# Two memory-value blocks moved within TensorE's order of the attention stage

**Trace summary.** The page is one execution under the profiler, slowest core; times in us unless marked ns, Lnnn a source line. Parts: engine busy times, 40 slices in busy tenths (PEclk is TensorE's granted clock), DMA queues, the critical chain, the costliest instruction groups (busy, mean ns, idle before and its releaser), DMA issues.

```text
span 720.1 us, 16094 instructions
## 1 busy us (share of the span) xinstructions
PE 611.8 (85%) x6076; PEld 449.4 (62%) x6076; DVE 396.9 (55%) x646; ACT 300.0 (42%) x560; POOL 77.5 (11%) x66
## 2 busy tenths in 40 slices
PE   3999999779799899999994399999999998879800
PEld 3988886678688788856783256655565654545500
DVE  3988213778845942450485634663726464644358
ACT  5964225397612534450112042643426345334232
POOL 1003500300000510000000610000000000000054
PEclk9999999989979999999997599999999999898955
DMA  9954733211332074174329539899999999999063
GB/s 292 361 119 163 247 117 93 31 60 59 121 97 76 1 245 164 59 245 164 118 87 374 211 102 348 298 399 397 399 398 376 398 397 398 398 396 372 22 229 128
DMA packets 89063, 161.25 MB, mean 224 GB/s; under 512 B 16705, under 2 KB 36289, under 8 KB 89025
## 3 DMA queue, kind: packets, MB, share of 16 engines
q1 hardware_dynamic: 82752, 139.78, 54.4%
q0 software_dynamic: 3776, 13.64, 5.5%
q10 hardware_dynamic: 2496, 7.34, 2.8%
HBM read 147.10 MB, written 13.63 MB: 223 GB/s over the span
## 4 chain that ended last, share of the span: by engine, by line
PE 52%; DVE 13%; SPq 9%; DMA 9%; issue 7%; ACT 7%; DVEq 1%; ACTq 1%; POOL 0%; POOLq 0%
PE psum L1984 10%; PE psum L1669 9%; PE psum L1671 9%; PE psum L1670 9%; SPq L562 9%; PE psum L2007 5%; DMA land<-in_w_up_e 4%; PE psum L1883 2%; PE psum L1867 2%; DVE wring L1100 2%; DMA x_rows<-xres 2%; PE psum L1993 2%; DVE xres L1135 1%; PE psum L1679 1%; DMA scr<-in_wk_mem 1%
## 5 line engine op out<-in xcount | busy, mean ns | idle before, releaser
L1984 PE MATMUL psum<-scr,kvm 128*32 128x256 f32 x2560 | 152.7, 390 | 10.8 <-DVE kvm L1601 9.8
L1984 PEld LDWEIGHTS psum<-scr,kvm 128*32 128x32 f32 x2560 | 81.4, 112 | 65.1 <-issue 17.3
L1100 DVE TENSOR_TENSOR wring<-stage,wring 128x1024 fp32r<-128x1024 f32 x42 | 52.3, 1275 | 94.8 <-ACT wring L695 94.6
L1582 DVE COPY scr<-land 128x2048 f32 x60 | 72.0, 1219 | 30.6 <-DMA land<-in_w_up_e 14.7
L2007 PE MATMUL psum<-scr,qs 128*32 128x256 f32 x1280 | 77.1, 381 | 3.6 <-issue 1.5
L1669 PE MATMUL psum<-actT,wring 128*128 128x512 f32 (+1 forms) x192 | 71.9, 375 | 3.5 <-DVE actT L1151 3.5
L1670 PE MATMUL psum<-actT,wring 128*128 128x512 f32 (+1 forms) x192 | 71.3, 371 | 0.0
L1671 PE MATMUL psum<-actT,wring 128*128 128x512 f32 (+1 forms) x192 | 71.3, 371 | 0.0
L1004 ACT ACTIVATE scr<-land 128x2048 f32 x30 | 57.2, 1907 | 19.8 <-PE psum L1984 10.8
L695 ACT ACTIVATE wring<-stage 128x1024 fp32r<-128x1024 f32 x42 | 42.9, 1061 | 52.6 <-PE psum L1671 36.7
L2007 PEld LDWEIGHTS psum<-scr,qs 128*32 128x32 f32 x1280 | 41.3, 110 | 31.7 <-issue 7.2
(11 more groups left out here) (262 smaller groups left out, 957.6 us busy)
## 6 DMA issues: line engine op xcount, KB each, us to landing
land<-in_w_gate_e SPq DMA_DIRECT2D x60, 512.0 KB, 11.5
land<-in_w_up_e SPq DMA_DIRECT2D x60, 512.0 KB, 11.8
land<-in_w_down_e SPq DMA_DIRECT2D x30, 1024.0 KB, 13.0
stage<-in_w_in SPq DMA_DIRECT2D x10, 512.0 KB, 5.2
moe_rows<-kvm ACTq DMA_DIRECT2D x40, 128.0 KB, 4.9
scr<-in_wk_mem SPq DMA_DIRECT2D x4, 1024.0 KB, 11.9
moe_rows<-qs POOLq DMA_DIRECT2D x8, 512.0 KB, 6.2
stage<-in_wv_mem SPq DMA_DIRECT2D x8, 512.0 KB, 4.5
```

The source lines that it names most:

```text
L1100: eng.tensor_tensor(wring[:, w % RING, 1, s], landed(w, h), wring[:, w % RING, 0, s].bitcast(F32), ALU.subtract).then_inc(w_lo, 1)
L1582: eng.tensor_copy(scr[:, i, :], land[:, bass.ds(((e + 1) & 1) * 6 + i, 1), :] .rearrange("p a n -> p (a n)")).then_inc(w_copied[i], 1)
L1984: i = eng.matmul(psum[j * GW:(j + 1) * GW, 2 + g % 2, 0:CB], xgT[:, k, gx * GW:(gx + 1) * GW], scr[:, k // 2, s:s + CB], start=k == 0, sto ...
```

**Timings so far.**

| | before |
|---|---|
| median of 3 runs | 725.38 us (723.65 to 730.56) |
| profiled execution | 722.2 us, span 720.1 us |
| TensorE busy | 611.8 us (85%) |
| VectorE busy | 396.9 us (55%) |
| ScalarE busy | 300.0 us (42%) |
| mean granted TensorE clock | 0.934 |

**Task.**

```python
# window attention, per chunk of 64 queries against 128 keys, with a learned sink per head
scores = einsum('bcqkgd,bcjkd->bkgcqj', qc, kb) * HEAD_DIM ** -0.5
m = maximum(max(scores), sink); p = exp(scores - m)
probs = p / (sum(p) + exp(sink - m))
out = einsum('bkgcqj,bcjkd->bcqkgd', probs, vb)
...
y_mix = concatenate([rms_norm(y_att), rms_norm(y_lru)]) @ w_out
x = layer_norm(ALPHA * x + y_mix)
...
v = mem @ wv        # "memory values": used only by the cross-attention that follows
```

**Modification.** Only the list ATTENTION is changed. The second memory-value block goes ahead of the first probability transposes, and the fourth goes behind the third ones. The PSUM groups get their banks by the new list. The programs of ScalarE and VectorE stay as they are: ScalarE still reads the fourth block ahead of the third transposes.

```diff
-ATTENTION = [("mv", 0), ("S", 0), ("S", 1), ("PT", 0), ("mv", 1), ("mv", 2), ("S", 2), ("O", 0), ("PT", 1),
-             ("mv", 3), ("O", 1), ("S", 3), ("PT", 2), ("O", 2), ("out", 0), ("PT", 3), ("out", 1), ("O", 3),
+ATTENTION = [("mv", 0), ("S", 0), ("S", 1), ("mv", 1), ("PT", 0), ("mv", 2), ("S", 2), ("O", 0), ("PT", 1),
+             ("O", 1), ("S", 3), ("PT", 2), ("mv", 3), ("O", 2), ("out", 0), ("PT", 3), ("out", 1), ("O", 3),
              ("out", 2), ("sq1", 0), ("sq0", 0), ("out", 3)]
```

**Outcome.** Change in run time: +1.2%.

| | before | after |
|---|---|---|
| median | 724.86 us (723.65 to 730.56, 4 runs) | 735.03 us (734.35 to 735.53, 4 runs) |
| ratio to before | | 1.0123 (95% interval 1.009 to 1.0157) |
| profiled execution | 722.2 us, span 720.1 us | 735.21 us, span 733.1 us |
| TensorE busy | 611.8 us (85%) | 618.4 us (84%) |
| VectorE busy | 396.9 us (55%) | 396.8 us (54%) |

The change makes the kernel 10.2 us slower by the medians (735.03 less 724.86). VectorE and ScalarE do the same work in the same busy time, so the loss is waiting; TensorE's extra 6.6 us of busy time goes with a lower granted clock (0.92 for 0.934).

What follows compares the result with a forecast made beforehand. The prediction took VectorE and ScalarE, not TensorE, to bound the attention stage. 725.4 us plus a 7 us shift at the stage's end gave 732.4, less a little for filled holes: 732.0 us, between 727.5 and 736.5.

Steps and rivals of the forecast that it cites:

- the first move would earn close to nothing: TensorE's 6.63 us hole ahead of the first transposes: filling it earns close to nothing, as ScalarE reads them only at 156.64.
- The rival: Attention stage: early fill keeps the clock up, shortens later output work, slack absorbs the wait; about 724 us, no chance given.
- the second move would make a wait on ScalarE: ScalarE reads the fourth block before tile 3's exponentials, which begin 7 to 9 us late; 4.5 to 6.5 remain after slack.
- VectorE's slack: Between tile 3's exponentials ending (178.95) and VectorE coming to them (181.58): absorbs 2.6 us of the delay.
- a bank would add a second wait: First output projection waits for tile 1's O bank, freed by ScalarE's square; last transposes come some 9 us late.
- the shift at the end of the stage: End of the attention stage: taken as 7 us later, with everything behind it starting from there.
- The mis-sized term: First output projection on TensorE, ahead of the last transposes: priced at 2.7 us or more.
- nothing would be given back later: Behind the attention stage, expert loads included: everything starts from the stage's end, so the 7 us shift stays whole.

**Why the prediction was right, and which of its terms was too small.**

**The main cause.** The kernel got 10.2 us slower (724.86 to 735.03 us) because TensorE now computes the fourth memory-value block behind the third probability transposes, while ScalarE's program still reads that block before it reads those transposes and takes tile 3's exponentials. With both moves kept and only ScalarE's read of the block put behind the exponentials and a weight split, the kernel took 723.99 us, a ratio of 0.9998 (0.9975 to 1.002) to the kernel before. ScalarE stood idle for 7.33 and 2.49 us ahead of the two reads of the block, and the transposes had been ready since about 176.2, 7 us before it took them at 183.45. So the late block, which nobody needed yet, held up the softmax. The Trainium skill says in TensorE: Matmul & The Clock Gate, section "Architectural detail: the array is 16× 32×32, not 1× 128×128", that the queue of ScalarE is strictly first in, first out. The trace agrees: in those 7 us ScalarE did not pass over the read that had to wait.

**That the first move would earn close to nothing: right.** It puts the second memory-value block, of about 6 us, into a hole of 6.63 us in TensorE ahead of the first transposes, and the hole shrinks to 0.69 us. With this move alone the kernel took 724.7 us, a ratio of 0.999 (0.9961 to 1.0019). ScalarE had work of its own and read the first transposes no earlier (156.60 after both moves, 156.64 before), and TensorE's saved time came back as idle time later (with this move alone, 3.84 us ahead of tile 3's scores). The rival, that the early block would keep the clock up and the wait would vanish in slack, did not come: from 161.5 to 174.2 the granted clock was 0.50 after both moves, 0.97 with the first alone and 1.00 before.

**That the second move would make a wait on ScalarE: right, and its size too.** The forecast let the exponentials of tile 3 begin 7 to 9 us late and VectorE's slack absorb 2.6 us, which left 4.5 to 6.5 us at tile 3's normalisation. The last exponential was 8.45 us late, and the normalisation started at 187.44 in place of 181.58, so 5.86 us late. The block was taken at 6 to 8 us and ran from 175.84 to about 183.2, 7.3 us, with a granted clock of 0.60 from 176 to 179.5 and 1.00 from 179.5 to 183.2. With the fourth block moved and the second left in its old place the kernel took 737.51 us, so this move carries the whole loss.

**That a bank would add a second wait: right in kind, too small in size.** By the new numbering the first output projection takes the bank of tile 1's attention output, which ScalarE frees by a square that comes behind its late exponentials. The last transposes stand behind the projection. The forecast priced the projection at 2.7 us or more, made these transposes some 9 us late, and took 7 us as the shift at the end of the stage. They were 12.45 us late at their start (195.74 for 183.29), and the end of the stage moved by 10.4 us (the read of the column sums at 214.63 for 204.24). Some 2 us were given back between the two, as in the forecast, so what it missed lies ahead of the transposes.

The mis-sized term is the projection: 5.2 us in place of 2.7, which is 2.5 of the 3.4 us missed there. The rest is its start: transposes 9 us late, at 192.3, with 2.7 us of projection ahead of them put it at 189.6, and it began at 190.49. The forecast allowed for a fallen clock in the memory-value block, but not in the projection that waits for the bank. Windows of TensorE after the change (stretch, length, busy time and instructions, granted clock, DMA share, GB/s) show what it cost:

```profile
183.20:190.50 7.30, 1.11 (x17) 0.90 0.00 1
190.50:195.70 5.20, 5.20 (x12) 0.50 0.61 189
196.80:199.50 2.70, 2.70 (x13) 1.00 0.00 1
203.40:207.60 4.20, 4.20 (x33) 0.82 0.83 262
207.60:214.60 7.00, 7.00 (x34) 0.50 0.29 115
```

TensorE was busy for 1.11 of the 7.30 us ahead of the projection, and then ran it at half clock: 12 matmuls in 5.2 us. The next projection, the same 12 matmuls at full clock, took 2.7 us. From 190.49 to 214.6 TensorE did not pause: projection, transposes, projection, attention output, projection and two sets of column sums in one row. In the kernel before, the chain of waits that ended last went through VectorE, ScalarE and a weight load (5.23 us, until 191.37) up to 198, and only the second set of column sums behind it was TensorE's. Now TensorE's own queue sets the end from 190.49 on, and the wait for the bank goes straight into it.

With the PSUM groups numbered by the old list, and both moves and ScalarE's order kept, the projection followed tile 2's attention output without a wait and ran at full clock (1.00 from 185.6 to 188.6). The square root behind the column sums then started at 210.06 in place of 215.07 (204.68 in the kernel before). By these traces, one of each kernel, that makes 5.0 us for the bank, with the lowered clock that follows its wait, and 5.4 us for ScalarE's late read. No run separates the wait for the bank from the lowered clock. The times give the bank less: 732.11 us with the old numbering, 2.9 us under the change, with overlapping intervals. And the bank costs nothing by itself: with the new numbering kept and only ScalarE's read moved, the square came at 183.62, the projection waited 0.18 us, and the whole loss was gone.

On the two levels the Trainium skill has numbers, in TensorE: Matmul & The Clock Gate, section "Wait — 56ns, not 53.3ns?": matmuls of 512 columns start every 426.7 ns at 1.2 GHz and every 215.7 ns at 2.4 GHz. The trace agrees with the first (0.43 us between starts in the projection after the wait). At full clock it shows 0.23 us, somewhat more than the Trainium skill's figure, and the measured one counts here.

**That nothing would be given back later: right.** All behind the stage starts from it: the loss is 10.4 us at the end of the stage, 12.0 us at the table matmuls of the expert stage (411.26 for 399.25) and 13.0 us in the spans of the two profiled executions. The medians differ by 10.2 us. Where the further 1.6 us between the end of the stage and the expert stage arose was not followed up.

**The chances.** The forecast gave 0.53 to a time within 1% and 0.43 to one slower by over 1%. What came, a ratio of 1.0123, was the second, less likely one of the two: the shift at the end of the stage was 10.4 us and not 7.

**What to carry to other kernels.**

When an operation moves in one engine's program, look up who reads its result and what stands behind that read: with engines that work in order, the reader's program must move along with the producer's. A PSUM bank handed out in turn changes its predecessor when the order changes, and this can tie an operation to a reader far behind. Moving work into an idle hole of an engine that does not set the end earned nothing here. Price also what the moved work leaves behind: a hole elsewhere, and matmuls at half clock after it.

**What the runs showed of the hardware that was not expected.**

The column sums (32 matmuls of 128x128 by 128x1) ran with TensorE busy without a break and yet at a granted clock of 0.50 from 207.6 to 214.6, where it had been at full clock for projections at 196.8 to 199.5. In the kernel before too, the second set ran at 0.58 from 198 to 204.2, where the first set had run at 1.00 from 193.6 to 197.3. So in these traces the stage that follows such sums starts slow although the engine did not idle ahead of it. The first matmuls of the output projection behind them came every 0.43 us until 219.5 after the change (until 209 before), and every 0.23 us from then on.
